# Positions and constants behind x on the second DMA queue, and the scaled identity with a signal of its own

**Trace summary.** How to read it: one execution, slowest core, us unless ns; L and a number is a source line. 1 busy time by engine, 2 the same in 40 slices (tenths; PEclk the granted TensorE clock), 3 DMA queues, 4 the chain that set the end, 5 groups by cost and what they waited for, 6 DMA issues and landing times.

```text
span 286.0 us, 5413 instructions; the slowest of 8 cores (262.3 to 286.0 us)
## 1 busy us (share of the span) xinstructions
PE 275.4 (96%) x1894; PEld 257.3 (90%) x1894; DVE 168.0 (59%) x354; ACT 103.3 (36%) x201; POOL 3.5 (1%) x15
## 2 busy tenths in 40 slices
PE   7599999999999999999999999999999999999894
PEld 6498999788999999999969999999999999998784
DVE  0389286487555453145355645687878776778523
ACT  2032015295511212031156334546455536643221
POOL 2000100000000000000000000000000000000000
PEclk9798888888888888888888888999999999999998
DMA  6999999910004930999992876899999999920002
GB/s 133 320 338 348 320 339 340 310 47 0 0 2 158 282 150 0 252 314 341 333 360 80 238 292 184 273 305 329 331 343 347 333 358 333 305 95 3 0 2 73
DMA packets 11546, 63.74 MB, mean 223 GB/s; under 512 B 1408, under 2 KB 2816, under 8 KB 4352
## 3 DMA queue, kind: packets, MB, share of 16 engines
q1 hardware_dynamic: 10512, 61.82, 65.6%
q10 hardware_dynamic: 1008, 1.57, 2.0%
HBM read 62.86 MB, written 0.52 MB: 222 GB/s over the span
## 4 chain that ended last, share of the span: by engine, by line
PE 90%; DVE 3%; DMA 3%; issue 1%; ACT 0%; SPq 0%; DVEq 0%; ACTq 0%
PE bank L693 27%; PE bank L359 7%; PE bank L608 6%; PE bank L365 6%; PE bank L352 5%; PE bank L354 4%; PE bank L353 4%; PE bank L702 3%; PE bank L714 3%; PE bank L703 3%; DMA slot<-lead 3%; PE bank L391 2%; PE bank L595 2%; PE bank L675 1%; PE bank L760 1%
## 5 line engine op out<-in xcount | busy, mean ns | idle before, releaser
L693 PEld LDWEIGHTS bank<-hT,slot 128*128 128x128 f32 x704 | 85.8, 198 | 2.2 <-issue 0.6
L693 PE MATMUL bank<-hT,slot 128*128 128x130 f32 x704 | 85.9, 283 | 0.0
L1239 DVE SCALAR_TENSOR_TENSOR conv_ab<-bank,conv,conv_ab 128x128 f32<-128x128 f32 x88 | 30.8, 350 | 26.4 <-ACT conv_ab L903 21.4
L903 ACT ACTIVATE conv_ab<-bank,conv 128x128 f32<-128x128 f32 x44 | 19.9, 453 | 19.9 <-PE bank L693 18.5
L948 DVE TENSOR_TENSOR down_lo<-slot,down_hi 128x1024 fp32r<-128x1024 f32 x22 | 26.8, 1216 | 0.0
L774 ACT ACTIVATE down_hi<-slot 128x1024 fp32r<-128x1024 f32 x22 | 23.1, 1049 | 5.3 <-DMA slot<-w_units 5.3
L359 PEld LDWEIGHTS bank<-slot,slot 128*128 128x128 f32 x160 | 22.2, 223 | 0.9 <-issue 0.6
L359 PE MATMUL bank<-slot,slot 128*128 128x130 f32 x160 | 22.2, 308 | 0.0
L948 DVE TENSOR_TENSOR part<-slot,part 128x512 fp32r<-128x512 f32 (+1 forms) x20 | 20.0, 1005 | 0.2 <-issue 0.2
L702 PE MATMUL bank<-down_hi,g_hi 128*128 128x512 f32 x44 | 19.5, 443 | 0.2 <-DVE g_hi L1255 0.2
L608 PE MATMUL bank<-mixT,slot 128*128 128x130 f32 x128 | 18.1, 309 | 0.0
(11 more groups left out here) (219 smaller groups left out, 413.1 us busy)
## 6 DMA issues: line engine op xcount, KB each, us to landing
slot<-w_units SPq DMA_DIRECT2D x49, 1024.0 KB, 11.7
slot<-x_units SPq DMA_DIRECT2D x6, 1024.0 KB, 27.3
slot<-lead SPq DMA_DIRECT2D x5, 256.0 KB, 10.8
gains<-ln SPq DMA_DIRECT2D x1, 1024.0 KB, 10.2
slot<-xw ACTq DMA_DIRECT2D x3, 256.0 KB, 8.1
slot<-lead ACTq DMA_DIRECT2D x2, 256.0 KB, 10.8
cst_b<-cst_b_in SPq DMA_DIRECT2D x1, 324.0 KB, 22.8
slot<-xw ACTq DMA_DIRECT2D x2, 128.0 KB, 3.4
```

The source lines that it names most:

```text
L693: last = mm(dst, w[:, part, k, :], hT[:, k, :], start=k == 0, stop=k == NK - 1)
L1239: last = V.scalar_tensor_tensor(out=c, in0=u, scalar=par[:, 2 - back:3 - back], in1=c, op0=ALU.mult, op1=ALU.add)
```

**Old kernel.**

- median of 3 runs: 287.95 us
- profiled execution, its own time: 287.51 us
- its span, slowest core (core 6): 286.0 us
- spans of cores 0 to 5: 262.3 to 263.4 us, mean granted clock 0.990 to 0.997
- spans of cores 6 and 7: 286.0 and 285.8 us, mean granted clock 0.887
- TensorE busy on core 6: 275.4 us
- TensorE busy on core 6 between 0 and 5, 5 and 10, 10 and 20 us: 3.59, 1.60, 9.40 us
- DMA on core 6 between 8 and 9, 9 and 10 us: 328, 317 GB/s
- bytes on ScalarE's and SyncE's queue, core 6, 0 to 14 us: 1.56 and 1.54 MB
- issue to landing on core 6: positions, constants `cst_a`: 6.5, 8.6 us
- issue to landing of the five pieces of `xw` on core 6: 3.3 to 8.9 us, median 6.7

**Computes.**

```python
def rotary(t, pos, inv_freq, rot_dim):
    half = rot_dim // 2
    ang = pos.astype(jnp.float32)[:, :, None] * inv_freq
    cos, sin = jnp.cos(ang)[:, :, None, :], jnp.sin(ang)[:, :, None, :]
    t1, t2 = t[..., :half], t[..., half:rot_dim]
    return jnp.concatenate([t1 * cos - t2 * sin, t2 * cos + t1 * sin, t[..., rot_dim:]], axis=-1)

def hybrid_token_mixer(x, pos, w_in, w_out, sinks):
    rq, rk, rv, rg, aq, ak, av = jnp.split(x @ w_in, IN_SPLITS, axis=-1)
    y_ret = retention(rq, rk, rv, rg, pos)                    # rotary on rq and rk
    y_att = sliding_window_sink_attention(aq, ak, av, sinks, pos)   # rotary on aq and ak
    return jnp.concatenate([y_ret, y_att], axis=-1) @ w_out

def reference(...):
    h = x
    h = layer_norm(ALPHA * h + hybrid_token_mixer(h, ...), ln1_g, ln1_b)
    h = layer_norm(ALPHA * h + conv_ffn(h, ...), ln2_g, ln2_b)
    return h + sigmoid(h @ w_ple_gate) * (p @ w_ple_proj)
```

**Modification.** The positions and `cst_a` leave SyncE's queue, where they stood between the pieces of `rk`, and are issued on ScalarE's queue behind the five pieces of `xw` and ahead of its two pieces of `akv`. The scaled identity gets the semaphore `alpha`, `filled` counts only the seven fills, GpSimd waits for its fills before it waits for `cst_b`, and TensorE waits for `alpha` before its first use of the scaled identity in the down projection.

```diff
-        filled = sem("filled")
+        filled, alpha_s = sem("filled"), sem("alpha")
...
-        FILLS = 8
+        FILLS = 7
...
             for j in range(len(LEAD_CUTS["rk"]) - 1):
                 sp.dma_start(lead_tile("rk", j), lead_part("rk", j)).then_inc(lead_in["rk"][j], 16)
-                if j == 1:
-                    sp.dma_start(posi[:, :], pos_in).then_inc(pos_s, 16)
-                if j == 2:
-                    sp.dma_start(cst_a[:, :], cst_a_in).then_inc(cst_a_s, 16)
             for j in (0, 2):
                 sp.dma_start(lead_tile("akv", j), lead_part("akv", j)).then_inc(lead_in["akv"][j], 16)
...
                     if f == 0:
-
+                        pe.wait_ge(alpha_s, 1)
                         for k in range(4 * half, 4 * half + 4):
                             mm(bank(D_BANK[half])[:, (k % 4) * P:(k % 4 + 1) * P], hT[:, k, HALO:QW],
                                alpha_ident[:, :], start=False, stop=False)
...
             for j in range(len(LEAD_CUTS["xw"]) - 1):
                 act.dma_start(lead_tile("xw", j), lead_part("xw", j)).then_inc(lead_in["xw"][j], 16)
+            act.dma_start(posi[:, :], pos_in).then_inc(pos_s, 16)
+            act.dma_start(cst_a[:, :], cst_a_in).then_inc(cst_a_s, 16)
             for j in (1, 3):
                 act.dma_start(lead_tile("akv", j), lead_part("akv", j)).then_inc(lead_in["akv"][j], 16)
...
+            pool.wait_ge(filled, FILLS)
             pool.wait_ge(cst_b_s, 16)
-            G.tensor_scalar(alpha_ident[:, :], ident, ALPHA, None, ALU.mult).then_inc(filled, 1)
-            pool.wait_ge(filled, FILLS)
+            G.tensor_scalar(alpha_ident[:, :], ident, ALPHA, None, ALU.mult).then_inc(alpha_s, 1)
+            pool.wait_ge(alpha_s, 1)
```

**Effect.** Faster: a run takes 6.2% less time than it did.

The changed kernel takes 270.67 us (median of 6 runs, 269.46 to 290.56), the kernel before, beside it, 288.42 us (median of 6, 287.85 to 288.87). The ratio is 0.9375, with a 95% interval of 0.93 to 0.9449. It compares executions of the changed kernel in which all eight cores keep their clock (five of its six; in the one of 290.56 us cores 2 and 3 had a mean granted clock of 0.89) with executions of the kernel before whose times are those of an execution in which two cores do not.

A forecast was written before the change was run, and what follows sets the result against it. The prediction took TensorE on the two slow cores to set the end, with one long early wait to shorten: 287.95 - 1.0 = 286.95 us, the signal adding nothing. It predicted 287.0 us, 8 in 10 between 286.2 and 288.1.

The forecast's parts named there:

- the gain that it named: Long wait at the start, in the key projection: 1.0 us less, from 287.95 to 286.95 us in all.
- the lower clock of cores 6 and 7: Slow cores' later matmuls: the clock of 0.81 acts on them as before, so the gain should reach the end whole.
- The wait in the key projection: TensorE's wait for the third pieces of the retention keys' weights: shrinks by 0.8 to 1.5 us, taken as 1.0.
- The angle work: VectorE, behind positions and constants: starts perhaps 1.3 us later than its 11.56 us.
- equal bytes: SyncE's and ScalarE's queues: about the same bytes by 14 us, so 131 KB fewer on one means about 262 KB fewer in all.
- 0.5 us to spare: ScalarE's copy of the attention keys: done at 26.8 us, wanted by TensorE at 28.32 less 1.0, so 0.5 us left.
- the forecast's own 1.3 us for the copy: ScalarE's copy of the attention keys: moves from 25.10 to 26.4 us, after angle work perhaps 1.3 us later.
- 1.0 us for TensorE: TensorE after the shortened first wait: wants the attention keys' copy 1.0 us sooner than 28.32 us.
- the way to no gain: Constants land over 2 us later, TensorE waits for the attention keys' copy what it had won: 288.2 us.
- The signal of its own for the scaled identity: Scaled identity: its signal takes away VectorE's wait of 5.14 us, worth nothing on core 6, where TensorE never waits for what follows.
- The 0.4 us that the forecast gives for the fast cores: Scaled identity's own signal: worth 0.4 us on the fast cores, which do not set the end.

**Why the prediction was wrong.**

The main cause of the measured gain is a clock, not a wait. In the profiled execution of the kernel before, cores 6 and 7 were granted 0.81 of TensorE's clock from about 22 to 181 us, and took 286 us where the other six took 263; its six timed runs, at 287.85 to 288.87 us, agree with that. In five of the six timed runs of the changed kernel every core kept its clock. With all cores at full clock the changed kernel takes 269.5 to 272 us and the kernel before 266.4 to 269.5 us. On a chip where both were run and the kernel before nearly always kept its clock (10 of 11 executions), the change was 1.2% slower (ratio 1.0118, 1.007 to 1.0167), and two thirds of its executions fell to the lower clock and took 289 to 293 us. So the 18 us are the difference between two clock histories. The change itself costs a core that keeps its clock 3 to 4 us: 266.9 us in the median against 263.2 us in the first measurement, 267.4 against 264.4 us on that other chip. The forecast of a faster kernel came true, but not by the gain that it named.

What shows that the clock can be moved by a few matmuls: on a chip where the kernel before fell in all seven executions (287.92 us), the same kernel with 14 throw-away matmuls in TensorE's first wait, of about 4 us, took 265.3 us and fell in none of four. Its cores that keep their clock took the same with and without the filling, 262.5 and 262.6 us. The changed kernel with that wait lengthened to 4.5 to 5.7 us took 291.13 us there and fell in all six.

The Trainium skill, TensorE: Matmul & The Clock Gate, Part 1 (The HAM clock gate), describes a peak-current limit that takes a whole die's TensorE clock to 13/16, which is 0.8125, and holds it while the load lasts. The level agrees with the 0.81 here. The rest differs, and the measurement decides: the 0.81 took one to three pairs of neighbouring cores at once, in many executions only one pair of a die, and in every profiled one it ended after 159 to 162 us while the matmuls went on.

- The forecast said that the lower clock of cores 6 and 7 would act on the same matmuls as before, so that a gain at the start reaches the end whole. This is the step that failed, and the largest: in the profiled execution of the changed kernel the 0.81 was absent, and core 6 took 265.9 us instead of 286.0. The clock was taken for a constant of the kernel, from one profiled execution and three times that agreed; three other chips show the kernel before at 267 us.
- The wait in the key projection was to shrink by 0.8 to 1.5 us. Right: its second part starts at 9.3 us instead of 10.6 in the median of the eight cores. What ends the wait is now a piece of x and no longer one of the key weights.
- The angle work, which waits for the constants, was to start 1.3 us later, a figure given without a sum. Mis-sized: it starts at 15.7 to 18.1 us instead of 11.1 to 12.1, 4.7 us later in the median. The forecast took the two DMA queues to move equal bytes. They moved equal numbers of packets: on core 6 of the changed kernel, between 12 and 16 us, SyncE's queue moved 219 packets with 1.03 MB, and ScalarE's 212 with 0.29 MB, as the rows of positions and constants are 1048 and 1160 bytes long and those of the weights 2048 and 8192.
- Therefore ScalarE's copy of the attention keys, with 0.5 us to spare in the forecast, held TensorE for up to 4.0 us. The 0.5 us was read from core 6, where at a clock of 0.81 TensorE wanted the copy only at 28.32 us. On the six cores that kept their clock it wanted it at 25.95 to 27.69 us:

```profile
25.95 0.60 PE L424 MATMUL bank<-ak_raw,cst_a 128*128 128x256 f32 x2
```

  The copy ended at 25.0 to 26.0 us on these cores. An estimate from these times, with the forecast's own 1.3 us for the copy and 1.0 us for TensorE, is that TensorE would have waited 0.3 to 1.5 us there. The forecast named this as the way to no gain, at 288.2 us, and gave it too little. With the copy put ahead of the sine in the changed kernel, a core that keeps its clock took 264.85 us, instead of 267.7 with the transfers moved and the copy behind the sine: it is 2.9 us of the loss. A pause of 1.1 to 3.0 us added at the same place to the kernel before raised the median span from 264.4 to 267.05 us.
- A term was left out: two of the four pieces of the attention weights stand behind the moved transfers, and TensorE waits 0.9 to 3.9 us for them. This uses up what the earlier start had won: with the copy out of the way a core still took 264.85 us, against 264.4 us for the kernel before.
- The signal of its own for the scaled identity was to be worth nothing at the end. Right: the kernel before with that signal alone gave a ratio of 1.0002 (0.9972 to 1.0032), though VectorE lost a wait of 5.1 us. The 0.4 us that the forecast gives for the fast cores is that of core 0; core 4 waited 0.8 us and the other four not at all.

What stays open: why the kernel before was slowed in every execution of the first measurement and on one chip of the experiments, but in 1 of 35 on three others. Its cores that keep their clock were faster where pairs fell (263.2 and 262.6 us) than where they did not (264.4 to 264.5 us), which no run explains. Open too is why moving the transfers lowered the odds in the first measurement (2 of the changed kernel's 7 recorded executions fell) and raised them on two chips (9 of 12, five of them with the signal left as it was). So what kept the clock up in the first measurement is not shown: it may be the change, on that chip, or something that no run varied. That the fall needs the first wait is shown for the kernel before on one chip. With the transfers moved, the 0.81 began at 14 us, ahead of the two new waits, and filling the first wait gave no fall in six executions; as neither kernel was seen to fall on that chip, this only makes it likely.

**What to carry to other kernels.**

When a few cores run at a lower granted clock than the rest, read the change from the cores that keep theirs, and measure on a second chip before a gain or a loss is put down to the change: here the same two kernels gave a ratio of 0.9375 in one place and 1.0118 in another. An early transfer moved behind 1 MB on another queue delays every chain that hangs on it, more so when its packets are short beside those of the other queue, so follow its consumers to the engine that sets the end, in program order, before counting what the front piece wins. An early wait of TensorE can cost more than its length; filling it with throw-away matmuls was worth 22 us on a chip where the kernel before was always slowed, and nothing to the cores that kept their clock.

**What was not expected of the hardware.**

- In the profiled executions the 0.81 lasts about the same time whenever it begins, 159 to 162 us: 22 to 181 us in the kernel before, about 14 to 173 us on cores 4 and 5 with the transfers moved (with some 3 us at 0.50 in between), 22.5 to 184.8 us on core 2 of the changed kernel with TensorE held in the key projection until all pieces are there. It costs a core 20 to 23 us in these. It is not always so: in an execution of the kernel before that took 306.19 us and was not profiled, cores 2 and 3 had a mean clock of 0.81 over their whole 304 us. Two lines of core 4 with the transfers moved:

```profile
14.00:15.00 1.00, 1.00 (x5) 0.88 (x4) 0.00 (x0) 0.59 (x2) 0.00 (x0) 0.81 0.90 282
...
172.00:176.00 4.00, 4.00 (x35) 3.96 (x34) 2.18 (x4) 1.71 (x3) 0.00 (x0) 0.94 0.68 156
```

- It takes neighbouring cores together (0 and 1, 2 and 3, 4 and 5, 6 and 7), up to three pairs at once, sometimes one pair of a die alone and sometimes both. In the execution of 306.19 us both pairs of one die were slowed, to means of 0.91 and 0.81.
- Two DMA queues that were both full shared by packets: from 12 to 16 us, on each of the eight cores of the changed kernel, their counts agree within 4%, while the bytes differ by a factor of 3.1 to 3.6.
- After its first wait TensorE restarts, on six of the eight cores of the kernel before, at the granted clock of 1.00, and falls to 0.50 (1.2 GHz) for some 3 us only afterwards: 0.66 in the mean from 10 to 14 us on core 6 before. The 24 matmuls of the key projection then take 7.1 us instead of 5.4.
